# A new order of the jobs in each head of a bidirectional mLSTM mixer, with the first tile's mix in its last head

## The chip, the cores and the metric

One core of a Trainium2 chip runs the whole program. The metric is the time of one execution on the device in microseconds (us). The engines of the core are TensorE (PE in the profile; its weight loads are PEld), VectorE (DVE), ScalarE (ACT), GpSimd (POOL) and SyncE (SP), which here only issues DMAs.

## The reference

One layer of a diffusion backbone works on 128 context tokens and 1024 latent tokens of width 1024, all in float32. For the latent tokens, which this change concerns:

```python
h   = rms_norm(x, g_norm1) * (1 + sc1) + sh1
bg, cg, xg, q, k, v, og, ig, fg = split(h @ w_in)        # 4 head groups of 128 columns in each kind
conv_out = bg * (conv3(cg * xg) + conv_b)                # short convolution in grid rows of 64
hm  = mlstm(q, k, v, ig, fg) + flip(mlstm(flip(...)))    # 4 heads, two directions, states in and out
ml_out = rms_norm(hm) * g_mlstm * sigmoid(og)
x   = x + ga1 * (concat([conv_out, ml_out]) @ w_out)
h2  = rms_norm(x, g_norm2) * (1 + sc2) + sh2
x   = x + ga2 * peer(h2)    # 8 heads, each token takes 16 of 16384 experts a head: rows u and v
y   = rms_norm(x, g_final)
```

`peer` scores the token against two sets of 128 keys, picks 16 experts in each of 8 heads, takes the dot product of the token with each expert's row `u`, weighs it (softmax times GELU) and sums the rows `v`. The context tokens go through the same layer with their own conditioning.

## The kernel before

The tokens lie in 9 tiles of 128, tile 0 being the context. Four stages follow one another, each a block at whose end the engines meet: modulation, context (the whole mixer of tile 0 and the choice of its experts), `mixer_stage` (L893, tiles 1 to 8, one head after the other) and `peer_stage` (L1336, the experts of tiles 1 to 8, one tile after the other, a gather of a 1 MB row pair for each of 1024 picks).

**Mixer, one head.** PE works through a list of jobs, `BODY` (L855). Each writes 1024 columns into one of two PSUM regions, taken in turn (`region_of`, L861: the job's index modulo 2), and must wait until the job before it in that region has been read (`take`, `region_free`). Jobs are: turns of k and v to token order (`ktok`, `vtok`), the scores `s`, per direction d the spread gate rows `u0`/`u1` and `a0`/`a1`, the outer products `kv0`/`kv1`, the numerators `num0`/`num1`, the turn `hT` of the normed sum, and seven projections of 16 matmuls of 512 columns each (L1042): `og`, `cg`, `xg`, `bg` for this head, `k`, `q`, `v` for the next one. Head 0 has no `og` and `cg`, head 3 no `k`, `q`, `v`.

ACT reads most regions (L1139), and `exps(d)` (L1152) turns `u` into weights and scales k with them; `divide(d)` (L1169) reads `num`. DVE has `weights(d)` (L1241, needs `exps`, `a` and the masked scores), `chain(d)` (L1252, seven dependent steps that carry the state over the tiles, reads `kv`), the product of `xg` (L1286), `combine(d)` (L1265, reads the denominators), the convolution (L1291 to L1299), the product of `bg` (L1308), the normalisation (L1316 to L1323) and the product with `hT` (L1328). `numerators(d)` on PE needs `weights(d)` and `chain(d)`.

**Context rows beside it.** DVE also works off the 256 expert rows of the context tile, 128 dot products (L1227) and then 128 accumulations into PSUM (L1231). `BESIDE` (L903) is written by hand: how many rows of each head stand at each of nine places between DVE's other steps. Its sum is 245; 10 more stand in the PEER stage's start (`BESIDE_MIX`), 1 after it. POOL gathers the rows (512 KB each) into a ring of 8 and, at the gather numbered `MASK_AFTER` of each head, masks the scores with two affine selects (L1022, L1025) that `weights(0)` waits for.

**Start of the PEER stage.** DVE writes the rows of the mixed heads to `mixed_rows`, SP stores them to HBM (`cat`), and each tile's `cat` is loaded back (L1423). PE multiplies it with `w_out` (L1507, 16 matmuls of 512 columns); DVE adds it to x, norms and modulates (`residual`, `modulate`, L1696 to L1718); PE turns it, makes query and scores of the first PEER head; DVE chooses the experts (L1623 to L1682); then POOL starts the gathers of tile 1 (L1471). For tiles 2 to 8 all this lies beside the gathers of the tile before.

Of the kernel before, what the change touches and what calls it, by code (L numbers as in the profile page):

```python
# [264 lines left out]
def context_stage(nc, ctx, t, ident, hT, gates, s, room, cx, og0, cg0):  # L265
# [11 lines left out]
    with ExitStack() as own:  # L277
# [577 lines left out]
BODY = ["ktok", "og", "vtok", "s", "u0", "a0", "cg", "kv0", "xg", "num0", "u1", "a1", "k", "kv1", "bg",  # L855
        "num1", "q", "v", "hT"]
# [36 lines left out]
def mixer_stage(nc, ctx, t, ident, hT, s, cx, wo, gfin, wo_in):  # L893
# [9 lines left out]
    BESIDE = ((22, 5, 7, 4, 4, 3, 7, 4, 13), (22, 5, 7, 4, 4, 3, 7, 7, 10), (22, 5, 7, 4, 4, 3, 7, 4, 13),  # L903
              (22, 5, 7, 4))
    MASK_AFTER = 22
    GELU_HEAD = 1
    with ExitStack() as own:
# [24 lines left out]
        region = [own.enter_context(nc.psum_tensor(f"region{r}", [P, 3 * BANK], F32)) for r in range(2)]  # L932
# [37 lines left out]
        with nc.Block() as block:  # L970
            @block.sync
            def _(sp):
# [38 lines left out]
            def _(pool):  # L1011
# [24 lines left out]
            def _(pe):  # L1036
                def project(name, head, free_at):
# [6 lines left out]
                    last.then_inc(jobs_done, 1)  # L1044

                def body(h):
# [28 lines left out]
                    def spread_rows(d):  # L1075
                        for src, name in ((neg_u, f"u{d}"), (decay, f"a{d}")):
                            take(name)
                            for a, b in ((0, BANK), (BANK, NL * P)):
                                last = nc.tensor.matmul(reg(name)[:, a:b], select[:, h], src[:, d, P + a:P + b],
# [827 lines left out]
```

## Time and profile before

| | us |
|---|---|
| median of 3 runs (lowest, highest) | 3542.92 (3541.54, 3543.36) |
| the profiled execution | 3546.86 |
| its span, first to last instruction | 3545.1 |
| mixer stage, four heads and store | 312 to 845 |
| from there to the first expert gather | 845 to 893.9 |
| gathers of the latent tiles to the end | 893.9 to 3545.1 |

A line of a timeline gives start and length in us, engine, line of the kernel and operation, output <- input, and in brackets how long the engine had been idle and what released it. The profile's mean granted TensorE clock is 0.941 of full speed, DMA engines move 372 GB/s on average.

### The profile page before, as it was taken

The page shows a single profiled execution, that of the slowest core. Times are in us where ns is not written, and L with a number is a line of the kernel's source. Part 1 is how long each engine was busy: PE and PEld are TensorE (multiplying, and loading weights), DVE is VectorE, ACT ScalarE, POOL GpSimd, SP SyncE. Part 2 cuts the span into 40 slices and gives each one's busy share as a digit, 9 for nine tenths or more (in the row PEclk, how much of TensorE's full clock was granted, in tenths as well). Part 3 has the DMA queues.
Part 4 walks back from the last instruction along what each step waited for, and adds up shares of the span by engine and source line. Part 5 has one row for each costly group of instructions (what it writes and reads, how often), then busy time and mean ns, then how long its engine had stood idle before and what let it go on. Part 6 is the DMA issues. An engine that isn't in the chain of part 4 may idle for free.

```text
span 3545.1 us, 33479 instructions
## 1 busy us (share of the span) xinstructions
PE 3002.4 (85%) x10068; PEld 1526.1 (43%) x10068; DVE 2505.7 (71%) x5976; ACT 946.6 (27%) x2420; POOL 1544.5 (44%) x1309
## 2 busy tenths in 40 slices
PE   5988789996688889888988888898888889888887
PEld 4754444443244444434443444444344434443342
DVE  3457787784777777777677777767777776677765
ACT  1212122121232222223232223223222322232322
POOL 0003675450444544445444444444444444444542
PEclk8988889997899999999999999999999999999999
DMA  8564788786999999999999999999999999999997
GB/s 353 176 193 159 272 330 298 272 297 241 373 415 410 408 419 416 400 420 420 416 406 420 411 414 408 420 415 412 417 403 414 404 417 420 402 417 420 416 414 329
DMA packets 227810, 1317.54 MB, mean 372 GB/s; under 512 B 24688, under 2 KB 44592, under 8 KB 95024
## 3 DMA queue, kind: packets, MB, share of 16 engines
q0 software_dynamic: 184320, 1208.04, 84.1%
q1 hardware_dynamic: 43312, 107.36, 8.3%
q8 instruction: 83, 1.36, 0.2%
q14 instruction: 95, 0.78, 0.1%
HBM read 1305.29 MB, written 10.01 MB: 371 GB/s over the span
## 4 chain that ended last, share of the span: by engine, by line
DVE 32%; PE 19%; DMA 16%; issue 4%; ACT 3%; DVEq 2%; POOL 1%; POOLq 0%
DMA room<-in_uv,expert 16%; DVE room L1779 15%; PE acc L1541 13%; PE mix L1507 3%; DVE wt L1692 2%; PE ps_q L1485 2%; ACT gelu L1598 2%; DVE work L1672 1%; DVE work L1676 1%; DVE picked L1679 1%; DVE ind L1640 1%; DVE ind L1633 1%; ACT diag L1604 1%; DVE work L1634 1%; DVE pos L1660 1%
## 5 line engine op out<-in xcount | busy, mean ns | idle before, releaser
L1541 PE MATMUL acc<-room,diag 128*128 128x512 f32 x4096 | 1941.2, 622 | 379.5 <-ACT diag L1604 379.4
L1471 POOL DMA_INDIRECT room<-in_uv,expert x1024 | 1242.5, 1213 | 1423.1 <-PE acc L1541 1214.0
L1779 DVE CUSTOM_DVE_ANT_0 room<-room,h 128x1024 f32<-128x1024 f32 x1024 | 1229.9, 1222 | 367.6 <-DMA room<-in_uv,expert 365.3
L1541 PEld LDWEIGHTS acc<-room,diag 128*128 128x128 f32 x4096 | 779.8, 198 | 1441.8 <-issue 1441.3
L1604 ACT ACTIVATE diag<-ident,wt 128x128 f32<-128x128 f32 x1024 | 375.8, 397 | 476.7 <-PE acc L1541 367.4
L1598 ACT ACTIVATE gelu<-dot 128x2 f32<-128x2 f32 x512 | 104.4, 204 | 1224.3 <-DVE dot L1779 1223.1
L1030 POOL DMA_INDIRECT room<-in_uv,cexpert x249 | 280.9, 1128 | 164.8 <-DVE acc L1231 88.2
L1042 PE MATMUL region<-hT_then_w_out,w 128*128 128x512 f32 x736 | 337.6, 619 | 1.9 <-ACT seen L1156 1.9
L1692 DVE SCALAR_TENSOR_TENSOR wt<-gelu,rz,ex 128x2 f32<-128x2 f32 x512 | 113.7, 222 | 264.2 <-ACT gelu L1598 264.2
L1485 PEld LDWEIGHTS ps_q<-h2T,wq 128*128 128x128 f32 x2048 | 241.4, 194 | 31.4 <-issue 31.2
L1485 PE MATMUL ps_q<-h2T,wq 128*128 128x128 f32 x2048 | 241.9, 277 | 1.2 <-ACT h2T L1580 1.2
L1042 PEld LDWEIGHTS region<-hT_then_w_out,w 128*128 128x128 f32 x736 | 145.6, 201 | 186.3 <-issue 186.3
L1227 DVE CUSTOM_DVE_ANT_0 room<-room,ch 128x1024 f32<-128x1024 f32 x128 | 153.2, 1236 | 26.3 <-DMA room<-in_uv,cexpert 24.6
L1231 DVE SCALAR_TENSOR_TENSOR acc<-room,acc 128x1024 f32<-128x1024 f32 x117 | 150.7, 1288 | 16.3 <-DMA room<-in_uv,cexpert 6.9
L1507 PE MATMUL mix<-hT_then_w_out,next_h 128*128 128x512 f32 x256 | 117.7, 605 | 8.8 <-DMA next_h<-scratch_cat 8.8
L1598 ACT ACT_TABLE_LOAD x79 | 101.4, 1283 | 1.4
L1779 DVE DVE_READ_ACCUMULATOR2_ANT dot<- 128x1 f32 x1024 | 85.0, 83 | 0.0
L1570 ACT ACT_TABLE_LOAD x64 | 82.1, 1283 | 1.2
L1507 PEld LDWEIGHTS mix<-hT_then_w_out,next_h 128*128 128x128 f32 x256 | 49.7, 194 | 71.8 <-issue 71.8
L1561 ACT COPY qs<-ps_q 128x256 f32<-128x256 f32 x64 | 23.8, 372 | 181.7 <-PE ps_q L1485 181.7
L414 POOL DMA_INDIRECT room<-in_uv,cexpert x4 | 4.0, 988 | 152.8 <-DVE cexpert L850 151.8
L454 PE MATMUL ctx_pp<-hT_then_w_out,w 128*128 128x512 f32 x160 | 69.3, 592 | 0.0
(308 smaller groups left out, 1990.8 us busy)
## 6 DMA issues: line engine op xcount, KB each, us to landing
w<-in_w_in SPq DMA_DIRECT2D x49, 512.0 KB, 4.9
room<-in_w_ada SPq DMA_DIRECT2D x12, 2048.0 KB, 17.3
room<-in_uv,expert POOLq DMA_INDIRECT x1024, 11.4
room<-in_wq SPq DMA_DIRECT2D x8, 1024.0 KB, 7.3
wq<-in_wq SPq DMA_DIRECT2D x1, 7168.0 KB, 25.7
xt<-in_x SPq DMA_DIRECT2D x9, 512.0 KB, 19.1
out_y<-x SPq DMA_DIRECT2D x9, 512.0 KB, 8.2
room<-in_w_out SPq DMA_DIRECT2D x2, 2048.0 KB, 11.6
```

The lines of the kernel that those rows point to most:

```text
L1030: nc.gpsimd.indirect_dma_start(out=ring[k % RS], out_offset=None, in_=t["uv_rows"], in_offset=bass.IndirectOffsetOnAxis(ap=s["cexpert"][:, ...
L1042: last = nc.tensor.matmul(reg(name)[:, a:b], w[:, PROJ[name], k, :], hT[:, k, P + a:P + b], start=(k == 0), stop=(k == KC - 1))
L1227: nc.vector.tensor_tensor_reduce(out=row, in0=row, in1=s["ch2"][:], scale=1.0, scalar=0.0, op0=ALU.mult, op1=ALU.add, accum_out=dot[:, k:k ...
L1231: nc.vector.scalar_tensor_tensor(out=acc[:], in0=row, scalar=wt[:, k - PICKS:k - PICKS + 1], in1=acc[:], op0=ALU.mult, op1=ALU.add).then_i ...
L1471: nc.gpsimd.indirect_dma_start(out=uv[:, k % RING, :], out_offset=None, in_=t["uv"], in_offset=bass.IndirectOffsetOnAxis(ap=expert[:, h % ...
L1485: last = nc.tensor.matmul(ps_q[:, half, :], wq[:, k, (2 * c + half) * P:(2 * c + half + 1) * P], h2T[:, k, :], start=(k == 0), stop=(k == ...
L1507: last = nc.tensor.matmul(mix[:, a * BANK:(a + 1) * BANK], cat[:, k, :], wo[:, k, a * BANK:(a + 1) * BANK], start=(k == 0), stop=(k == KC ...
L1541: last = nc.tensor.matmul(acc[i % 2][:, a * BANK:(a + 1) * BANK], diag[:, k % DIAG, :], uv[:, k % RING, D + a * BANK:D + (a + 1) * BANK], ...
L1598: nc.scalar.activation(gelu[:, h % 2, ks], dot[:, h % 2, ks], ACT.Gelu).then_inc(gelued, 1)
L1604: nc.scalar.activation(diag[:, k % DIAG, :], ident[:], ACT.Copy, scale=wt[:, h % 2, k:k + 1]).then_inc(diagonal, 1)
L1692: nc.vector.scalar_tensor_tensor(out=wt[:, h % 2, ks], in0=gelu[:, h % 2, ks], scalar=rz[:, h % 2:h % 2 + 1], in1=ex[:, h % 2, ks], op0=AL ...
L1779: last = nc.vector.tensor_tensor_reduce(out=uv[:, k % RING, 0:D], in0=uv[:, k % RING, 0:D], in1=h2[:], scale=1.0, scalar=0.0, op0=ALU.mult ...
```

## The change

PE's job order becomes ... `num0`, `k`, `a1`, `u1`, `bg`, `kv1`, `q`, `num1`, `v`, `hT`: after `num0` a projection stands between any two of the steps that hand work to another engine and back. ACT and DVE follow: ACT reads `k` and `a1` ahead of `exps(1)`, and `q` ahead of `divide(1)` after a wait for `weights(1)` (which reads the old q); DVE does the product of `bg` ahead of `chain(1)`. The rows of `BESIDE` are spread anew and sum to 256; `MASK_AFTER` is 12 in head 0 and 22 in the others.

The first tile's `cat` no longer goes through HBM: DVE writes its 128 columns of each head's two products into `cat0` also. In head 3 PE multiplies seven of its eight parts with `w_out` before and after `hT` (`mix_first`), and the last part when `hT` has been read. The gate, gain and shift vectors that its residual needs are loaded in head 3 beside it, and the gain is prepared there; the PEER stage begins with the load of x, then the query weights, and loads the vectors for the later tiles last (their gain is made after the first choice, and the gather of row 6, whose slot holds `g2`, waits for it).

```diff
-BODY = ["ktok", "og", "vtok", "s", "u0", "a0", "cg", "kv0", "xg", "num0", "u1", "a1", "k", "kv1", "bg",
-        "num1", "q", "v", "hT"]
+BODY = ["ktok", "og", "vtok", "s", "u0", "a0", "cg", "kv0", "xg", "num0", "k", "a1", "u1", "bg", "kv1", "q",
+        "num1", "v", "hT"]
...
-    BESIDE = ((22, 5, 7, 4, 4, 3, 7, 4, 13), (22, 5, 7, 4, 4, 3, 7, 7, 10), (22, 5, 7, 4, 4, 3, 7, 4, 13),
-              (22, 5, 7, 4))
-    MASK_AFTER = 22
+    BESIDE = ((12, 3, 8, 4, 15, 5, 0, 13, 4), (22, 7, 9, 4, 16, 6, 0, 12, 4), (21, 6, 8, 4, 15, 4, 0, 13, 4),
+              (20, 6, 8, 3))
+    MASK_AFTER = (12, 22, 22, 22)
...
+        mix0 = region[1][:, 0:2 * BANK]
+        cat0 = s["cat0"]
...  SyncE, at "bg" of the last head
+                            sp.wait_ge(jobs_done, job_done(h, "bg"))
+                            for a in range(2):
+                                sp.dma_start(wo[:, :, a * BANK:(a + 1) * BANK],
+                                             t["w_out"][:, :, a * BANK:(a + 1) * BANK]).then_inc(wo_in[a], 16)
+                            sp.wait_ge(ready, 2 * HEADS)
+                            for vector, v in (("gate1", 2), ("gain", 4), ("shift", 3)):
+                                sp.dma_start(cx[vector], mod_vector(t, 1, v)).then_inc(vec0_in, 16)
+                            sp.dma_start(gfin, t["g_final"].partition_broadcast(P)).then_inc(gfin_in, 16)
+                            sp.wait_ge(jobs_done, job_done(h, "num1"))
+                            sp.dma_start(cx["g2_first"], t["g_norm2"].partition_broadcast(P)).then_inc(vec0_in, 16)
...  TensorE
+                def mix_first(a, ks):
+                    for k in ks:
+                        nc.tensor.matmul(mix0[:, a * BANK:(a + 1) * BANK], cat0[:, k, :],
+                                         wo[:, k, a * BANK:(a + 1) * BANK], start=(k == 0),
+                                         stop=(k == 2 * HEADS - 1))
...
-                    spread_rows(1)
                     project_next("k")
+                    spread(decay, "a", 1)
+                    spread(neg_u, "u", 1)
+                    project_own("bg")
                     outer(1)
-                    project_own("bg")
+                    project_next("q")
                     numerators(1)
-                    project_next("q")
                     project_next("v")
+                    known = range(2 * HEADS - 1)
+                    if h == HEADS - 1:
+                        wait_evicted(pe, h, "bg")
+                        pe.wait_ge(wo_in[0], 16)
+                        mix_first(0, known)
                     pe.wait_ge(h_ready, h + 1)
...
+                    else:
+                        pe.wait_ge(wo_in[1], 16)
+                        mix_first(1, known)
+                        pe.wait_ge(cat0_ready, 2)
+                        for a in range(2):
+                            mix_first(a, [2 * HEADS - 1])
...  ScalarE
                     divide(0)
+                    evict_next("k")
+                    evict("a1", qa, tiles("a1"))
                     exps(1)
-                    evict_next("k")
+                    if h == GELU_HEAD:
+                        context_gelu()
+                    act.wait_ge(ready, 2 * h + 2)
+                    evict_next("q")
                     divide(1)
...  VectorE
-                    chain(1)
-                    beside(h, 6)
                     dve.wait_ge(jobs_done, job_done(h, "bg"))
                     dve.wait_ge(mixed_out[0], h * 16 + 16)
+                    nc.vector.tensor_tensor(cat0[:, h, :], toks("bg")[:, 0:P], y[:, 0:P], ALU.mult)
                     nc.vector.tensor_tensor(mixed[:, 0], toks("bg"), y[:], ALU.mult)\
                         .then_inc(free[region_of("bg")], 1)
+                    beside(h, 6)
+                    chain(1)
                     beside(h, 7)
                     combine(1)
...  PEER stage, SyncE
-                sp.dma_start(cat, t["cat"][0]).then_inc(cat_in, 16)
                 sp.dma_start(next_x[:], t["x"][1]).then_inc(x_in, 16)
+                sp.dma_start(wq[:, :, 0:2 * P], t["wq"][:, :, 0:2 * P]).then_inc(first_in, 16)
+                sp.dma_start(keys[:], t["keys"]).then_inc(first_in, 16)
+                sp.dma_start(wq[:, :, 2 * P:], t["wq"][:, :, 2 * P:]).then_inc(fixed_in, 16)
+                sp.dma_start(gate2[:], mod_vector(t, 0, 5)).then_inc(gate2_in, 16)
+                sp.dma_start(x1[:], t["x1c"]).then_inc(c_x1_in, 16)
                 sp.dma_start(g2, t["g_norm2"].partition_broadcast(P)).then_inc(latent_in, 16)
...
-                for quarter in range(4):
-                    pe.wait_ge(wo_in[quarter // 2], 16 + 16 * (quarter // 2))
-                    mix_quarter(0, quarter)
                 turn(0)
```

The PSUM tensors of both stages become parts of one tensor `banks`, so that the mix of the first tile outlives the mixer stage.

## Rows read from the trace of the kernel before

**Rows 1.** Busy time by stretch: heads 0 to 3, start of PEER, the rest.

```profile
core 0: us, PE busy (x) PEld busy (x) DVE busy (x) ACT busy (x) POOL busy (x), PEclk, DMA share, GB/s
312.00:452.60 140.60, 105.62 (x312) 56.25 (x312) 104.24 (x181) 27.48 (x76) 94.50 (x74) 0.82 0.82 289
452.60:594.10 141.50, 129.08 (x376) 64.34 (x376) 105.64 (x173) 33.46 (x82) 90.64 (x74) 0.91 0.83 302
594.10:733.20 139.10, 128.41 (x376) 64.06 (x376) 109.87 (x110) 31.98 (x80) 66.80 (x71) 0.92 0.78 289
733.20:841.50 108.30, 87.98 (x280) 47.55 (x280) 70.22 (x79) 28.90 (x77) 38.74 (x40) 0.85 0.68 250
841.50:893.90 52.40, 30.01 (x108) 19.25 (x108) 28.76 (x53) 3.50 (x7) 3.00 (x5) 0.73 0.75 285
893.90:3545.10 2651.20, 2268.53 (x6612) 1088.61 (x6612) 1929.07 (x4902) 758.08 (x1971) 1242.47 (x1024) 0.96 1.00 410
```

**Rows 2.** Timeline of PE, heads 0 and 1: its pauses and two projections.

```profile
363.04 0.77 PE L1100 MATMUL region<-vtok,seen 128*128 128x129 f32 x2 [16.65 <-DVE states L1258]
...
373.36 3.44 PE L1079 MATMUL region<-neg_u,select 4*128 4x512 f32 x4 [4.64 <-DVE room L1286]
381.91 3.78 PE L1079 MATMUL region<-decay,select 4*128 4x512 f32 x4 [5.11 <-ACT room L1173]
385.61 16.56 PE L1042 MATMUL region<-hT_then_w_out,w 128*128 128x512 f32 x32
...
403.80 13.90 PE L1042 MATMUL region<-hT_then_w_out,w 128*128 128x512 f32 x32
...
452.78 1.94 PE L1060 MATMUL region<-ident,kT 128*128 128x128 f32 x8 [3.18 <-DVE mixed_rows L1328]
...
513.70 3.78 PE L1079 MATMUL region<-neg_u,select 4*128 4x512 f32 x4 [2.67 <-DVE room L1286]
```

**Rows 3.** Timeline of POOL, the two selects, in head 0.

```profile
338.55 1.40 POOL L1022 TENSOR_SCALAR_AFFINE_SELECT sT_back<-room 128x1024 f32<-128x1024 f32 x1
346.22 1.48 POOL L1025 TENSOR_SCALAR_AFFINE_SELECT room<-room 128x1024 f32<-128x1024 f32 x1 [6.27 <-issue]
```

**Rows 4.** Timeline of DVE, heads 0 and 1.

```profile
347.74 0.17 DVE L1247 COPY dec<-room 128x8 f32<-128x8 f32 x1 [0.98 <-POOL room L1025]
...
423.45 0.16 DVE L1268 COPY den<-region 128x6 f32<-128x6 f32 x1
...
432.29 1.23 DVE L1323 TENSOR_TENSOR room<-room,den 128x1024 f32<-128x1024 f32 x1
...
452.55 1.22 DVE L1227 CUSTOM_DVE_ANT_0 room<-room,ch 128x1024 f32<-128x1024 f32 x1
...
485.39 0.08 DVE L1227 DVE_READ_ACCUMULATOR2_ANT c_dot<- 128x1 f32 x1
488.02 0.17 DVE L1247 COPY dec<-room 128x8 f32<-128x8 f32 x1 [2.56 <-POOL room L1025]
```

**Rows 5.** Timeline of DVE, head 2: 18 accumulated rows and the wait for the masks.

```profile
599.53 24.77 DVE L1231 SCALAR_TENSOR_TENSOR acc<-room,acc 128x1024 f32<-128x1024 f32 x18
625.76 0.17 DVE L1247 COPY dec<-room 128x8 f32<-128x8 f32 x1 [1.45 <-POOL room L1025]
```

**Rows 6.** Timeline of PE, head 3 and the mix of the first tile.

```profile
838.21 1.97 PE L1122 MATMUL region<-ident,room 128*128 128x128 f32 x8 [10.52 <-DVE room L1323]
849.00 16.96 PE L1507 MATMUL mix<-hT_then_w_out,next_h 128*128 128x512 f32 x32 [8.83 <-DMA next_h<-scratch_cat]
```

**Rows 7.** Timeline of DVE, POOL and SP around the start of PEER.

```profile
867.31 1.23 DVE L1702 TENSOR_TENSOR next_x<-next_x,next_h 128x1024 f32<-128x1024 f32 x1
...
893.88 0.94 POOL L1471 DMA_INDIRECT room<-in_uv,expert  x1 [43.11 <-DVE expert L1681]
...
845.31 0.33 SPq L1423 DMA_DIRECT2D next_h<-scratch_cat  x1
```

**Rows 8.** DMA issues of 825 to 845 us: KB each, us to landing.

```profile
hT_then_w_out<-in_w_out SPq DMA_DIRECT2D x2, 2048.0 KB, 12.7
```

More of the change, by code:

```diff
@@ L931, in mixer_stage @@
         acc = cx["acc"]
-        region = [own.enter_context(nc.psum_tensor(f"region{r}", [P, 3 * BANK], F32)) for r in range(2)]
+        region = [cx["banks"][:, 3 * r * BANK:3 * (r + 1) * BANK] for r in range(2)]
+        mix0 = region[1][:, 0:2 * BANK]
+        cat0 = s["cat0"]
+        cat0_ready, vec0_in, gfin_in = t["started"], t["x_in"][0], t["x_in"][2]
         w_in = s["w_in"]
@@ L1017, in _ @@
                     nc.gpsimd.memset(t["junk"][:, 2 + d:3 + d], 1.0).then_inc(mixed_out[d], 16)
-                starts = [sum(map(sum, BESIDE[:h])) for h in range(HEADS)]
+                mask_at = [sum(map(sum, BESIDE[:h])) + MASK_AFTER[h] for h in range(HEADS)]
                 for k in range(cx["early"], cx["begun"]):
-                    if k - MASK_AFTER in starts:
-                        wait_evicted(pool, starts.index(k - MASK_AFTER), "s")
+                    if k in mask_at:
+                        wait_evicted(pool, mask_at.index(k), "s")
                         nc.gpsimd.affine_select(out=sT_back[:], in_=sT, compare_op=ALU.is_ge, fill=0.0, base=0,
@@ L1073, in body, with spread @@
                     last.then_inc(jobs_done, 1)
[L1075 to L1079, printed above, removed]
-                                                        start=True, stop=True)
-                            last.then_inc(jobs_done, 1)
+                    def spread(src, name, d):
+                        take(f"{name}{d}")
+                        for a, b in ((0, BANK), (BANK, NL * P)):
+                            last = nc.tensor.matmul(reg(f"{name}{d}")[:, a:b], select[:, h], src[:, d, P + a:P + b],
+                                                    start=True, stop=True)
+                        last.then_inc(jobs_done, 1)
                     def outer(d):
@@ L1468, in _ @@
                                 pool.wait_ge(c_read, 2 * PICKS)
+                            if row == 6:
+                                pool.wait_ge(gained, 1)
                             if row >= RING:
@@ L1832, in build @@
                  "wt": rows[:, 15, P:2 * P],
+                 "gate1": rows[:, 1], "gain": rows[:, 2], "shift": rows[:, 3], "g2_first": rows[:, 10],
                  "rows_in": [ctx.enter_context(nc.semaphore(f"c_rows_in{j}")) for j in range(8)],
```

64 lines of the change are left out of this document (34 added, 30 removed).

## The prediction

> **What bounds the kernel now.** I read the stretches first [rows 1]. From 893.9 us to the end the DMA engines are busy 1.00 of the time at 410 GB/s: 1024 gathers, 2651.2 us, which the change leaves alone. What it touches lies ahead of that, so the question is when the first expert gather starts, now 893.88 [rows 7]. The four heads take 140.6, 141.5, 139.1 and 108.3 us with neither PE nor DVE full: head 1 has PE busy 129 and DVE 106 of 141.5. A head is thus a chain of hand-overs, and I walked along it in the timelines of PE and DVE [rows 2, 4]: PE waits 16.65 us in head 0 for `chain(0)`, then 4.64 for the product of xg, 5.11 for `divide(0)`, and 3.18 for the product of hT. After the last hT come the end of the block, the load of `cat` (8.83 us in which PE idles) and the mix, 16.96 us [rows 6].
>
> **Prices.** A projection is 16 matmuls, 13.9 us; after a pause that has taken the granted clock down to 1.2 GHz, 16.6 to 16.9 [rows 2, 6]. A context row costs DVE 1.15 us while dot products run on end and 24.77/18 = 1.38 as an accumulation [rows 4, 5]; the 22 dots at the start of head 1 took (485.4 - 452.55)/22 = 1.49 each, as DMA was late for them [rows 4]. From `combine(1)` to the end of the norming product are 433.5 - 423.45 = 10.1 us [rows 4]. I take the masks as 347.7 - 338.55 = 9.2 us of POOL, during which no gather is issued [rows 3, 4].
>
> **Head 0.** The masks go from behind the 22nd row to behind the 12th. They can then start at about 325 us instead of 338.55, so `weights(0)` starts at 334 instead of 347.74. Three rows follow instead of five, waiting for gathers as before (4.7 us from the masks to the first), and `chain(0)` ends near 347, just as xg leaves PE. The wait of 16.65 us is gone; `num0` ends at 350.5. What is late next is the product of xg: k needs its region, and DVE has 8 rows (10.2 us with one DMA wait) and the product ahead of that: k starts at 358 after a pause of 7.8, and takes 16.8, to 375. Meanwhile DVE does 4 rows, `combine(0)` and the convolution to 367.5 and 15 rows to 385; `a1` and `u1` (1.8 each) have no wait, since k covered `divide(0)`: that is the 5.11. bg ends at 392.5. DVE does `weights(1)` and 5 rows to 394 and the product of bg to 395.4; q waits for that 1 us, ends at 409, `num1` at 412.7, v at 426.5. `chain(1)` and 13 rows end at 413.3, the norm at 423.5, 4 rows at 428: hT (427.5) waits for DVE, and the head ends at **429.6 instead of 452.8: 23 us less**, with 64 rows instead of 69.
>
> **Head 1** has 80 rows instead of 69. PE runs from ktok to `num0` as before, 513.7 - 2.7 - 452.8 = 58 us [rows 2]. The masks wait for `s`, so `weights(0)` can't start before some 31.5 us into the head, as in head 2 (625.8 less its start at 594.2) [rows 1, 5]; now it is 35.4 [rows 4]. 7 rows, `chain(0)`, 9 rows and the product of xg then last until 62: k starts 4 us after `num0` and takes 16.7. 4 rows, `combine(0)`, convolution, 16 rows bring DVE to 90, `weights(1)`, 6 rows and the product of bg to 100.8; `kv1` is done at 97.2. So q waits 3.6 us, at the low clock again, to 117.5, and v ends at 134.8. DVE: `chain(1)`, 12 rows at 1.38, the norm, 4 rows, hT: **138.3 us instead of 141.5**. DVE is now the engine that is late at three places; the 11 more rows eat what the order brings.
>
> **Head 2**, 75 rows at 1.38 instead of 69: in the same way k waits 1.6 us, q 6.3, hT about 2: **139.1, as before**. The head starts at 568 and ends at 707.
>
> **Head 3** has no projections for a next head. Before, `kv1` and `chain(1)` lay beside bg; now bg comes first. From the product of xg on: three rows and `combine(0)`, `divide(0)` to 67.4 into the head, `a1` and `u1` at 1.2 GHz to 74.7, bg to 89.4, then exposed `kv1` 1.8, `chain(1)` 3, `num1` 5.5 after the pause, `combine(1)` to norm 10.3: hT starts **110.3 us into the head instead of 104.9** [rows 1, 6], at 817.3.
>
> **The first tile.** `w_out` (two loads, 12.7 us to landing [rows 8]) is issued when bg ends, 796.4: the halves land at about 807 and 811, nothing else being loaded. 7 of the 16 matmuls of the mix run behind `num1` and end before 817.3, at no cost. Behind hT (1.5 us) stand 7 more, 7 x 16.96/16 = 7.4, and the last two, 1.8. They end at 828; the block ends with them, no longer with the store, which is now covered. Then x is the first load: 3.7 us, as `cat` was landing in (845.31 to 849.00) [rows 6, 7], where before it was hidden. It is a new wait of DVE, and all of the chain stands behind it. From the sum with x to the first gather, 893.88 - 867.31 = 26.6 us [rows 7], stays. 828.3 + 3.9 + 26.6 = **858.8 instead of 893.88**. From the start of hT that is 41.5 instead of 55.7.
>
> Small parts: eight products of 128 columns (0.3 us each) on DVE, in places where it is late, 2 us, in the sums above; the wait of ACT for `weights(1)` ahead of q ends 20 us before q does, and `exps` and `divide` stand ahead of it; the row gathers that left the start of PEER lay beside the mix and cost nothing there. SP moves the vectors behind 7 MB of query weights. 11.6 MB (the former loads without cat) at the former 285 to 410 GB/s [rows 1] take 28 to 41 us against 30.5 until the first gather: what is left, 0 to 4 MB, would lengthen the DMA-bound rest by 0 to 10 us. I take 0, since before, all of it had landed 10 us ahead of the first gather. The gather of row 6 waits for a gain made from these vectors; five gathers of 1 MB ahead of it (13 us) hide that.
>
> **The sum.** 140.6 + 141.5 + 139.1 + 104.9 + 55.7 + 312.1 = 893.9 becomes 117.5 + 138.3 + 139.1 + 110.3 + 41.5 + 312.1 = 858.8. With 2651.2 us of gathers and 1.8 outside the span the profiled execution goes from 3546.9 to 3511.8; the median lies 3.9 below it: **3508 us**.
>
> **Rivals.**
> - *PE sets the pace.* DVE's rows fit between and PE never pauses for them. For: DVE is busy 106 of 141.5 us in head 1, and 11 rows more make 121. Then heads 1 and 2 take 58 + 4 projections of 13.8 + small jobs 9.7 + 4 = 127, and head 0 loses its 7.8 us pause: 11 + 12 + 8 = 31 less, but 4 of it come back as DMA: 3481. Against: the rows stand in blocks of 8 to 16 just ahead of the steps that PE needs.
> - *The rows cost their full price.* If the new order saves no wait beyond head 0, heads 1 and 2 grow by 11 x 1.24 + 6 x 1.38 = 22 us on what they take now: 141.5 and 139.1 become 155 and 147, 25 more than the walk: 3533.
> - *Gathers become the bound; slower.* In heads 0 and 1 all 144 dots run at the 1.49 us of the stretch where DMA was late, instead of 1.15: 144 x 0.34 = 49 us on DVE, which is late there; 3557. It decides from 1.15 + 35/144 = 1.39 us a row on. For: DMA share 0.82, 0.83 in these heads, which get shorter. Against: 80 rows and the weights of head 1 are 42 + 4 MB, 112 us at 410 GB/s, of 138. The Trainium skill (SBUF — State Buffer, Who interferes with whom) would have it come from another side: a DVE instruction in a two-port mode keeps GpSimd from writing the descriptors of a gather, and one with two SBUF inputs, as the dots are, contends with GpSimd instructions that read SBUF, as the masks do. No row here shows a gather that stood still for a dot.
> - *The mix isn't hidden*: `w_out` lands later than the start of hT. It has 6 us in hand; each us beyond costs one, up to 3522. In my own range.
>
> On the pauses the Trainium skill (TensorE: Matmul & The Clock Gate, HAM oscillation) says that a pause of some us throttles the array again, each time anew. By that rule the waits for k and q in heads 1 and 2 cost more than their length; the projections after a pause [rows 2] agree, and I have priced them so.
>
> **Chances.** Forecast 0.64; PE's pace 0.14; full price 0.15; gathers 0.07. The forecast's own range is 3494 to 3524 (each head 3 us, tail 4, leftover loads up to 10). With parts of both neighbours: 3487 to 3530. A run can be told from no change beyond about 0.2%, 7 us. Faster: 0.64 + 0.14 + 0.11 of the full price = 0.89; same 0.04; slower 0.07.
>
> **What would show it.** Head 0: `weights(0)` starts near 334 and no wait ahead of `num0`; a pause ahead of k. Heads 1 and 2: pauses of 2 to 6 us ahead of k and q, ended by DVE's products of xg and bg, and lengths near 138. Head 3: hT about 110 us in. Then 16 matmuls on `region` by the new lines, no cat load, and a first gather near 859. Wrong would be: heads near 127 (PE's pace), DVE waits for gathers above 40 us in sum (gathers), a wait for x or the query weights of over 5 us, or DMA busy without gathers past 859.

## The result, and the profile after

| | before | after |
|---|---|---|
| median (lowest, highest; 6 runs each) | 3542.89 (3541.54, 3544.05) | 3525.82 (3523.55, 3536.63) |
| the profiled execution | 3546.86 | 3523.55 |
| first expert gather | 893.88 [rows 7] | 871.58 |
| from there to the end | 2651.2 [rows 1] | 2650.2 |

Ratio 0.9952, 95% interval 0.994 to 0.9965: 17 us faster, where 35 were forecast (3508). Busy time by stretch of the changed kernel (heads 0 to 3 from turn to turn; then from `hT` of head 3 to the first expert gather; then the rest), columns as in [rows 1]:

```profile
core 0: us, PE busy (x) PEld busy (x) DVE busy (x) ACT busy (x) POOL busy (x), PEclk, DMA share, GB/s
313.11:437.46 124.35, 102.59 (x312) 54.59 (x313) 98.52 (x173) 27.71 (x76) 90.88 (x69) 0.86 0.88 320
437.46:584.67 147.21, 129.37 (x377) 64.73 (x377) 119.92 (x190) 33.79 (x82) 100.97 (x84) 0.92 0.89 324
584.67:723.36 138.69, 129.08 (x376) 64.32 (x377) 117.97 (x118) 32.20 (x80) 72.35 (x77) 0.93 0.84 308
723.36:830.94 107.58, 93.13 (x287) 49.08 (x287) 67.58 (x77) 29.12 (x77) 29.36 (x31) 0.89 0.61 223
830.94:871.58 40.64, 23.21 (x88) 16.73 (x89) 17.11 (x44) 3.48 (x7) 0.15 (x2) 0.72 0.78 297
871.58:3521.80 2650.22, 2262.12 (x6628) 1090.23 (x6626) 1928.45 (x4902) 758.96 (x1971) 1243.20 (x1024) 0.96 1.00 411
```

The rest did not move, so the first gather carries everything. Laid against the walk:

| | forecast | measured | off by |
|---|---|---|---|
| start of the stage | 312.1 | 313.1 | +1.0 |
| head 0 | 117.5 | 124.3 | +6.9 |
| head 1 | 138.3 | 147.2 | +8.9 |
| head 2 | 139.1 | 138.7 | -0.4 |
| head 3 up to `hT` | 110.3 | 107.6 | -2.7 |
| `hT` to the first gather | 41.5 | 40.6 | -0.9 |
| first gather | 858.8 | 871.6 | +12.8 |

Two heads miss, and head 1 is longer than before the change (147.2 against 141.5). PE's pauses there, in the timeline of PE of the changed kernel (answering to [rows 2]; projections are L1050 now):

```profile
348.37 0.46 PE L1113 MATMUL banks<-vtok,seen 128*128 128x129 f32 x2 [0.95 <-DVE states L1286]
360.19 16.11 PE L1050 MATMUL banks<-hT_then_w_out,w 128*128 128x512 f32 x32 [8.01 <-DVE room L1314]
400.74 16.31 PE L1050 MATMUL banks<-hT_then_w_out,w 128*128 128x512 f32 x32 [5.10 <-DVE mixed_rows L1335]
...
493.75 0.46 PE L1113 MATMUL banks<-vtok,seen 128*128 128x129 f32 x2 [2.87 <-DVE states L1286]
506.12 16.53 PE L1050 MATMUL banks<-hT_then_w_out,w 128*128 128x512 f32 x32 [6.91 <-DVE room L1314]
547.36 13.97 PE L1050 MATMUL banks<-hT_then_w_out,w 128*128 128x512 f32 x32 [2.02 <-DVE mixed_rows L1335]
```

The wait of 16.65 for `chain(0)` has become 0.95, and k waits 8.01 for the product of xg (7.8 forecast). From there q is the first to slip: 5.10 instead of 1. What DVE waited for, in its timeline (answering to [rows 4]; dots are L1255 now, weights L1275):

```profile
335.66 0.17 DVE L1275 COPY dec<-room 128x8 f32<-128x8 f32 x1 [0.98 <-POOL room L1033]
...
369.25 1.23 DVE L1255 CUSTOM_DVE_ANT_0 room<-room,ch 128x1024 f32<-128x1024 f32 x1
...
382.09 1.23 DVE L1255 CUSTOM_DVE_ANT_0 room<-room,ch 128x1024 f32<-128x1024 f32 x1 [2.44 <-DMA room<-in_uv,cexpert]
...
390.93 0.17 DVE L1275 COPY dec<-room 128x8 f32<-128x8 f32 x1
...
473.40 0.17 DVE L1275 COPY dec<-room 128x8 f32<-128x8 f32 x1 [2.53 <-POOL room L1033]
...
477.88 1.23 DVE L1255 CUSTOM_DVE_ANT_0 room<-room,ch 128x1024 f32<-128x1024 f32 x1 [1.86 <-DMA room<-in_uv,cexpert]
...
482.47 1.23 DVE L1255 CUSTOM_DVE_ANT_0 room<-room,ch 128x1024 f32<-128x1024 f32 x1 [3.35 <-DMA room<-in_uv,cexpert]
```

The 15 rows from 369.25 to 390.93 took 21.7 us, not 17.5, and `weights(0)` of head 1 started 473.40 - 437.46 = 35.9 us into the head, not 31.5. Each wait names a gathered row. The timeline of POOL over the dots, where a gather is issued:

```profile
371.59 1.99 POOL L1038 DMA_INDIRECT room<-in_uv,cexpert  x1 [0.30 <-issue]
373.88 1.98 POOL L1038 DMA_INDIRECT room<-in_uv,cexpert  x1 [0.30 <-issue]
376.17 1.99 POOL L1038 DMA_INDIRECT room<-in_uv,cexpert  x1 [0.30 <-issue]
378.46 1.98 POOL L1038 DMA_INDIRECT room<-in_uv,cexpert  x1 [0.30 <-issue]
380.75 0.94 POOL L1038 DMA_INDIRECT room<-in_uv,cexpert  x1 [0.30 <-issue]
...
464.09 1.10 POOL L1030 TENSOR_SCALAR_AFFINE_SELECT sT_back<-room 128x1024 f32<-128x1024 f32 x1
472.28 1.09 POOL L1033 TENSOR_SCALAR_AFFINE_SELECT room<-room 128x1024 f32<-128x1024 f32 x1 [7.09 <-issue]
```

A gather costs POOL 0.94 us, but while DVE runs one dot behind another it costs up to 1.99, and the next begins 2.29 us after it: two dots of 1.147. Once DVE stands (379.6 to 382.1, waiting for the row) it is 0.94 again. POOL then issues more slowly (2.29 us) than DVE reads (1.15), and the ring of 8 runs dry. The masks of head 1 stand in POOL's order behind these gathers, and so come late as well. Between its two selects POOL idles 7.09 us: there the kernel has a `drain`, and the second select begins only when the gathers already issued have landed. In head 0 the last of them was issued at 324.51 and landed at 333.4, and the second select began at 333.87. In all 52 pairs of selects of the 13 traces it began 0.4 to 3.5 us behind that landing, after 5.0 to 10.8 us of idling, so most of the price of the masks is this wait. No run takes the `drain` out. Of the 132 gathers issued up to the last dot, 41 took over 1.5 us, the mean being 1.30. The kernel before has the same in its own trace (42 of 132, mean 1.29). The first of these three lines stands beside `weights(1)` (L1249, from 389.00), which has two operands in SBUF as a dot has, the other two beside dots:

```profile
389.23 1.80 POOL L1030 DMA_INDIRECT room<-in_uv,cexpert  x1 [0.30 <-issue]
391.34 1.97 POOL L1030 DMA_INDIRECT room<-in_uv,cexpert  x1 [0.30 <-issue]
393.61 1.99 POOL L1030 DMA_INDIRECT room<-in_uv,cexpert  x1 [0.30 <-issue]
```

The end of the mixer, in the timelines of PE, DVE and POOL of the changed kernel (answering to [rows 6] and [rows 7]):

```profile
820.55 6.17 PE L1056 MATMUL banks<-hT_then_w_out,wg 128*128 128x512 f32 x14
830.94 1.09 PE L1142 MATMUL banks<-ident,room 128*128 128x128 f32 x8 [4.21 <-DVE room L1352]
831.87 9.59 PE L1056 MATMUL banks<-hT_then_w_out,wg 128*128 128x512 f32 x18
...
845.57 1.22 DVE L1741 TENSOR_TENSOR next_x<-next_x,next_h 128x1024 f32<-128x1024 f32 x1 [2.42 <-DMA next_x<-in_x]
...
871.58 0.95 POOL L1513 DMA_INDIRECT room<-in_uv,expert  x1 [29.69 <-DVE expert L1719]
```

Seven matmuls of the mix (14 records) lie ahead of `hT`, nine behind it in 9.6 us; no `cat` load is left. The sum waits for x, and the first gather follows 26.0 us behind it. A little earlier than that gather, at 867.59, PE stood 5.62 us waiting for the query weights of the second PEER head, and the last vector landed at about 875; neither held up the first gather or the rest (2650.2).

### The profile page after: what moved, and what is told of

Read it like the earlier page. It is cut to its first block, busy times and chain, and to the rows that moved or that the text cites. A ratio compares the mean times of both kernels' runs of the same rounds, so it can differ in the third digit from the quotient of the medians.

```text
span 3521.8 us, 33491 instructions
## 1 busy us (share of the span) xinstructions
PE 2992.5 (85%) x10068; PEld 1525.2 (43%) x10068; DVE 2507.5 (71%) x5985; ACT 948.5 (27%) x2420; POOL 1545.3 (44%) x1309
## 4 chain that ended last, share of the span: by engine, by line
DVE 31%; PE 18%; DMA 17%; issue 4%; ACT 3%; DVEq 2%; POOL 1%; POOLq 0%
DMA room<-in_uv,expert 17%; DVE room L1820 15%; PE banks L1579 7%; PE acc L1579 6%; PE banks L1548 3%; DVE wt L1730 2%; ACT gelu L1636 2%; PE banks L1527 2%; DVE work L1714 1%; DVE work L1710 1%; DVE picked L1717 1%; DVE ind L1678 1%; DVE ind L1671 1%; ACT diag L1642 1%; DVE pos L1698 1%
## 5 line engine op out<-in xcount | busy, mean ns | idle before, releaser
L1579 PE MATMUL acc<-room,diag 128*128 128x512 f32 x2048 | 960.1, 617 | 197.2 <-ACT diag L1642 197.0
L1579 PE MATMUL banks<-room,diag 128*128 128x512 f32 x2048 | 972.1, 624 | 181.8 <-ACT diag L1642 181.8
L1579 PEld LDWEIGHTS banks<-room,diag 128*128 128x128 f32 x2048 | 392.1, 199 | 711.0 <-issue 710.9
L1579 PEld LDWEIGHTS acc<-room,diag 128*128 128x128 f32 x2048 | 386.8, 197 | 722.4 <-issue 722.2
L1636 ACT ACTIVATE gelu<-dot 128x2 f32<-128x2 f32 x512 | 104.4, 204 | 1209.6 <-DVE dot L1820 1208.7
L1050 PE MATMUL banks<-hT_then_w_out,w 128*128 128x512 f32 x736 | 342.9, 627 | 28.6 <-DVE room L1314 15.8
L1527 PEld LDWEIGHTS banks<-h2T,wq 128*128 128x128 f32 x2048 | 243.5, 195 | 37.0 <-issue 31.1
L1527 PE MATMUL banks<-h2T,wq 128*128 128x128 f32 x2048 | 244.0, 279 | 6.8 <-DMA wq<-in_wq 5.6
L1050 PEld LDWEIGHTS banks<-hT_then_w_out,w 128*128 128x128 f32 x736 | 147.1, 203 | 215.6 <-issue 215.6
L1255 DVE CUSTOM_DVE_ANT_0 room<-room,ch 128x1024 f32<-128x1024 f32 x128 | 153.8, 1243 | 31.4 <-DMA room<-in_uv,cexpert 29.9
L1548 PE MATMUL banks<-hT_then_w_out,next_h 128*128 128x512 f32 x224 | 100.7, 593 | 0.0
L1599 ACT COPY qs<-banks 128x256 f32<-128x256 f32 x64 | 23.8, 372 | 182.8 <-PE banks L1527 182.8
```

The source lines that it names most:

```text
L1050: last = nc.tensor.matmul(reg(name)[:, a:b], w[:, PROJ[name], k, :], hT[:, k, P + a:P + b], start=(k == 0), stop=(k == KC - 1))
L1255: nc.vector.tensor_tensor_reduce(out=row, in0=row, in1=s["ch2"][:], scale=1.0, scalar=0.0, op0=ALU.mult, op1=ALU.add, accum_out=dot[:, k:k ...
L1527: last = nc.tensor.matmul(ps_q[:, half, :], wq[:, k, (2 * c + half) * P:(2 * c + half + 1) * P], h2T[:, k, :], start=(k == 0), stop=(k == ...
L1548: last = nc.tensor.matmul(mix[:, a * BANK:(a + 1) * BANK], cat[:, k, :], wo[:, k, a * BANK:(a + 1) * BANK], start=(k == 0), stop=(k == KC ...
L1579: last = nc.tensor.matmul(acc[i % 2][:, a * BANK:(a + 1) * BANK], diag[:, k % DIAG, :], uv[:, k % RING, D + a * BANK:D + (a + 1) * BANK], ...
L1636: nc.scalar.activation(gelu[:, h % 2, ks], dot[:, h % 2, ks], ACT.Gelu).then_inc(gelued, 1)
```

## The experiments

**Theory A:** DVE's dots, with two operands in SBUF, hold up POOL's gathers; that is the whole excess of heads 0 and 1. **Rival B:** the row reads are short of DMA bandwidth there, whatever POOL does. **Rival C:** the order of DVE's rows is wrong, whatever the gathers do. All runs together (ratios to the kernel before on the same chip; us of the profiled execution; "long" counts gathers over 1.5 us of the 131 or 132 up to the last dot, "waits" sums DVE's waits for gathered rows):

| run | ratio (95%) | heads 0, 1, 2 | to `hT` | tail | first gather | long | waits |
|---|---|---|---|---|---|---|---|
| before | 1 | 140.7, 141.5, 139.1 | 104.8 | 55.7 | 893.9 | 42 | 31.5 |
| after | 0.9952 (0.994, 0.9965) | 124.3, 147.2, 138.7 | 107.6 | 40.6 | 871.6 | 41 | 33.6 |
| e1 | 0.9959 (0.9947, 0.9971) | 126.2, 146.5, 138.0 | 107.6 | 41.0 | 875.8 | 46 | 34.6 |
| e2 | 0.9915 (0.9902, 0.9928) | 119.7, 141.3, 138.7 | 107.8 | 41.1 | 862.1 | 1 | 21.3 |
| e3 | 0.9977 (0.9969, 0.9986) | 135.6, 136.4, 138.9 | 104.4 | 53.3 | 879.9 | 0 | 22.5 |
| e4 | 0.9971 (0.996, 0.9982) | 138.4, 142.6, 138.6 | 107.2 | 38.7 | 877.2 | 49 | 31.1 |
| e5 | 0.9897 (0.9882, 0.9912) | 115.8, 137.5, 133.6 | 110.3 | 41.0 | 850.8 | 43 | 31.1 |
| e6 | 0.9864 (0.9849, 0.9879) | 108.6, 131.6, 137.1 | 109.3 | 41.0 | 840.6 | 0 | 21.4 |
| e7 | 0.9941 (0.9927, 0.9955) | 130.0, 141.1, 138.0 | 109.5 | 39.1 | 870.8 | 48 | 33.0 |
| e8 | 0.9984 (0.9974, 0.9994) | 135.4, 148.1, 138.2 | 107.1 | 40.5 | 884.6 | 42 | 34.1 |
| e9 | 0.9883 (0.9869, 0.9897) | 114.8, 134.4, 138.2 | 107.5 | 39.1 | 845.2 | 0 | 21.0 |
| e10 | 0.9849 (0.9837, 0.9862) | 107.2, 129.3, 128.2 | 106.0 | 47.6 | 833.3 | 1 | 19.7 |
| e11 | 0.9852 (0.9836, 0.9868) | 108.7, 131.9, 129.2 | 110.1 | 42.1 | 834.0 | 2 | 20.9 |

The stage starts anywhere between 311.2 and 316.5 us, and the same head with the same code differs by 1 to 4 us (e10 and e11, which are the same code up to the last gathers of the mixer, differ by 2.6 in head 1 and 4.1 in head 3, with the mean granted clock at 0.96 and 0.95, 0.90 and 0.86). A head of a single trace says no more than that.

**e1, the changed kernel again**, beside e2 to e4.

> The changed kernel unaltered, on the chip and beside the runs of the other three, as their measure. Both theories expect its profile to repeat: first expert gather near 872 us, heads of about 124, 147, 139 us, and hT of head 3 108 us into that head.

It stands where it stood (0.9959), and its trace shows the same two heads long.

**e2, the dots' vector in PSUM.** The accumulator in PSUM is idle during the dots; it holds the vector until the accumulations begin. DMA traffic, rows and order stay.

```diff
-                nc.vector.memset(acc[:], 0.0)
+                nc.vector.tensor_copy(acc[:], s["ch2"][:])
...
                         if k == PICKS:
+                            nc.vector.memset(acc[:], 0.0)
...
-                            nc.vector.tensor_tensor_reduce(out=row, in0=row, in1=s["ch2"][:], ...
+                            nc.vector.tensor_tensor_reduce(out=row, in0=row, in1=acc[:], ...
```

> The changed kernel, but the dot products of the context rows read the token vector from the idle PSUM accumulator instead of SBUF, so each has one SBUF input, not two. Theory A (a dot with two SBUF inputs holds up GpSimd, so gathers take up to 1.99 us instead of 0.94 and the rows come late in heads 0 and 1): the gathers of the dot phase fall from a mean of 1.30 us to about 0.95, DVE's DMA waits there from 30 us to under 15, heads 0 and 1 lose 6 to 15 us together, time about 3512 to 3518. Theory B (the rows are late because the 16 DMA engines are full when bunched rows and weights meet): gather issue times may change, but waits and time stay, 3523 to 3527. Theory C (DVE is just out of time, its own instructions sum too high): the same or, if a PSUM operand makes a dot slower, longer.

POOL's timeline at the same place, DVE's dots running:

```profile
438.17 0.94 POOL L1038 DMA_INDIRECT room<-in_uv,cexpert  x1 [0.30 <-issue]
439.41 0.93 POOL L1038 DMA_INDIRECT room<-in_uv,cexpert  x1 [0.30 <-issue]
440.65 0.94 POOL L1038 DMA_INDIRECT room<-in_uv,cexpert  x1 [0.30 <-issue]
441.89 0.94 POOL L1038 DMA_INDIRECT room<-in_uv,cexpert  x1 [0.30 <-issue]
...
463.44 1.09 POOL L1033 TENSOR_SCALAR_AFFINE_SELECT room<-room 128x1024 f32<-128x1024 f32 x1 [8.38 <-issue]
```

The mean gather is 0.95 us instead of 1.30 and DVE waits 12 us less. The masks of head 1 end, and `weights(0)` starts, 464.56 - 433.19 = 31.4 us into the head: the 31.5 of the forecast. The 15 rows of head 0, in DVE's timeline, take 386.07 - 368.52 = 17.55 us, the 17.5 of the forecast:

```profile
368.52 1.22 DVE L1258 CUSTOM_DVE_ANT_0 room<-room,acc 128x1024 f32<-128x1024 f32 x1
...
386.07 0.08 DVE L1258 DVE_READ_ACCUMULATOR2_ANT c_dot<- 128x1 f32 x1
```

Heads 0 and 1 lose 4.6 and 5.9 us, 10.5 of their excess of 15.8 (11.7 against e1). Theory A thus holds for some two thirds of the excess, not for the whole of it, and B by itself is out, since the same bytes now come in less time. What is left of the waits is B's: up to the last dot they fell from 29.9 to 18.0 us, not under the 15 expected. DVE's timeline of e2, where rows come as the DMA engines bring them:

```profile
450.11 1.22 DVE L1258 CUSTOM_DVE_ANT_0 room<-room,acc 128x1024 f32<-128x1024 f32 x1 [0.77 <-DMA room<-in_uv,cexpert]
...
451.40 1.22 DVE L1258 CUSTOM_DVE_ANT_0 room<-room,acc 128x1024 f32<-128x1024 f32 x1
...
452.69 1.22 DVE L1258 CUSTOM_DVE_ANT_0 room<-room,acc 128x1024 f32<-128x1024 f32 x1
```

From 442 to 460 us the DMA engines are busy 0.95 of the time at 382 GB/s, and the rows come 1.29 us apart where a dot takes 1.15. A row of 0.524 MB at the 410 GB/s of [rows 1] takes 1.28 us, an estimate that fits: a long run of dots can't keep up 1.15 us a row, and the 15 rows of head 0 did so nearly because rows had landed ahead of them.

The groups of POOL, of e2 and then of the changed kernel (count, busy us, mean ns, idle before):

```profile
L1038 POOL DMA_INDIRECT room<-in_uv,cexpert x252 | 237.9, 944 | 167.4 <-DVE acc L1262 88.0 <-DVE c_dot L1258 46.5 <-issue 32.6
```

```profile
L1038 POOL DMA_INDIRECT room<-in_uv,cexpert x252 | 283.9, 1127 | 135.9 <-DVE acc L1259 81.7 <-issue 45.9 <-DVE c_dot L1255 8.2
```

46 us of POOL are gone with one operand moved. The Trainium skill (SBUF — State Buffer, Who interferes with whom) says that a DVE instruction with two SBUF inputs contends with a GpSimd instruction that reads SBUF. The trace agrees, 1.30 against 0.95 us, if a gather counts as one that reads (its row numbers lie in SBUF; no run separates that reading from the writing of descriptors). The same section reports `tensor_tensor`, with two such inputs, as not stalling a DMA; for this gather the measurement decides.

**e3, the same edit in the kernel before.**

> The same edit on the kernel before. Theory A: gathers of the dot phase at about 0.95 us here too; but the rows are less bunched and PE sets the pace, so 2 to 8 us less: 3535 to 3541. Theory B and C: 3543, within 2 us.

No gather is long here either, and heads 0 and 1 take 5 us less each. So the contention was a cost of both kernels; the change neither made nor removed it. What was wrong is that the walk took the rows without it. By the medians the edit brings 8 us here and 16 in the changed kernel (0.9959 to 0.9915); the profiles show some 10 us of the two heads in both.

**e4, the first tile's mix alone:** the changed kernel with the old job order (ACT's and DVE's too), rows and masks. Of the 11 rows that stood at the start of PEER or behind it, 4 lie in head 3 and 7 beside the query.

```diff
-BODY = [..., "num0", "k", "a1", "u1", "bg", "kv1", "q", "num1", "v", "hT"]
+BODY = [..., "num0", "u1", "a1", "k", "kv1", "bg", "num1", "q", "v", "hT"]
...
+    BESIDE = ((22, 5, 7, 4, 4, 3, 7, 4, 13), (22, 5, 7, 4, 4, 3, 7, 7, 10), (22, 5, 7, 4, 4, 3, 7, 4, 13),
+              (22, 5, 7, 4, 0, 0, 4))
+    MASK_AFTER = (22, 22, 22, 22)
```

> The old order of jobs and the old places of rows (4 of the 11 remaining rows before the product of bg in head 3, where DVE waits 11 us, 7 while PE turns and queries in the first tile), with the first tile's mix on chip. By my steps: heads as before, hT of head 3 at about 838, the tail from there 40.6 as in the changed kernel instead of 55.7, so 15 us less, about 3528. Rival: the tail only seems shorter because the new order hides it, and mix alone brings under 8 us.

The tail falls from 55.7 to 38.7 us; `hT` comes 2.4 us later into head 3. By the medians this part is 10 to 12.5 us (15 expected) of the 17.

**e7, mix and early masks in head 0**, otherwise e4, and **e8**, the changed kernel with the masks of head 0 late again:

```diff
-    BESIDE = ((22, 5, 7, 4, 4, 3, 7, 4, 13), ...
-    MASK_AFTER = (22, 22, 22, 22)
+    BESIDE = ((12, 3, 8, 4, 13, 5, 7, 4, 13), ...
+    MASK_AFTER = (12, 22, 22, 22)
```

```diff
-    BESIDE = ((12, 3, 8, 4, 15, 5, 0, 13, 4), ...
-    MASK_AFTER = (12, 22, 22, 22)
+    BESIDE = ((22, 3, 8, 4, 5, 5, 0, 13, 4), ...
+    MASK_AFTER = (22, 22, 22, 22)
```

> The old order of jobs with the mix on chip (as the run of the mix alone), and in head 0 the masks after 12 rows: 69 rows in head 0 as there, placed 12, 3, 8, 4, 13, 5, 7, 4, 13. By my step on head 0 the 16.5 us wait for chain(0) goes whatever the order of the jobs, a wait of some 6 us for the product of xg comes, so head 0 falls from 138 to 126 to 130 and the time by 8 to 12 us, to 3524 to 3527 where the changed kernel takes 3533: then the new order of jobs is worth nothing with its rows. Rival: the order is what makes room for it, and the time stays within 3 us of the mix alone.

> The changed kernel with one part undone: in head 0 the masks come after 22 rows again, which stand ahead of weights(0), and 5 instead of 15 rows after the convolution; 64 rows as before. If the masks' place makes the gain of head 0, PE waits about 16 us for chain(0) again and head 0 goes from 124 to 126 us back to 136 to 139: 10 to 14 us more than the changed kernel, about 0.3 to 0.4% of the time, close to the mix alone. If the new order of jobs makes it, head 0 stays under 130.

PE in head 0 of e8, timeline:

```profile
364.42 0.77 PE L1113 MATMUL banks<-vtok,seen 128*128 128x129 f32 x2 [14.37 <-DVE states L1286]
374.83 15.38 PE L1050 MATMUL banks<-hT_then_w_out,w 128*128 128x512 f32 x32 [5.16 <-DVE room L1314]
```

The wait for `chain(0)` is back, and head 0 with it: 135.4 instead of 124.3. The early masks, with the ten rows that pass behind them, give 8.4 us of head 0 with the old order too (138.4 to 130.0). And e7, which has the old order of jobs throughout, is as fast as the changed kernel (0.9941 against 0.9952 and 0.9959, intervals overlapping). So the new order of jobs, with its rows, gained nothing by itself: what it saves in head 0 it gives back in head 1, 147.2 against 141.1.

**e5, rows moved** away from the places where PE stood waiting for DVE (third place of heads 0 and 1: 8 to 2, 9 to 5), into head 3 and the start of PEER; ACT's gelu of the context behind `divide(1)` (not run by itself):

```diff
-    BESIDE = ((12, 3, 8, 4, 15, 5, 0, 13, 4), (22, 7, 9, 4, 16, 6, 0, 12, 4), (21, 6, 8, 4, 15, 4, 0, 13, 4),
-              (20, 6, 8, 3))
+    BESIDE = ((12, 3, 2, 4, 14, 5, 0, 13, 4), (22, 7, 5, 4, 15, 6, 0, 8, 4), (21, 6, 8, 4, 12, 4, 0, 12, 4),
+              (20, 6, 8, 3, 9, 4))
...
-    BESIDE_MIX, BESIDE_QUERY = 0, 0
+    BESIDE_MIX, BESIDE_QUERY = 0, 7
```

> The changed kernel with its context rows moved (dots still read both operands from SBUF): heads 0 to 3 get 57, 71, 71, 50 rows instead of 64, 80, 75, 37, 7 rows lie beside the first tile's turn and query, and the GELU of the context follows the square root in head 1. If DVE's lateness ahead of k, q and hT is what heads 0 to 2 lose (theory A and C alike), k and hT wait less and heads 0 to 2 lose 18 to 25 us in sum, heads 3 and tail keep their length: 12 to 20 us less than the changed kernel. If PE or DMA sets the length there (theory B), the moved rows bring under 4 us.

The pause ahead of k in head 0 is gone, head 1 takes 137.5, and the first gather comes 21 us earlier, at 0.9897, with as many long gathers as ever (43). C holds beside A: the places of the rows are worth more (0.9952 to 0.9897) than the contention (0.9959 to 0.9915). **e6** is e2 and e5 together:

> Both edits on the changed kernel: rows moved as in the run before this one, and the dots read the token vector from PSUM. Theory A: the two add up only in part, since less rows ahead of k leave less to be late; 22 to 30 us less than the changed kernel, about 3505 where the changed one takes 3533. It should be the fastest here. If only one of them counts, it equals the better one.

Heads 0 and 1 are 108.6 and 131.6: at 31.3 us less than the changed kernel in these two, the gains add up (10.5 in e2, 18.2 in e5), where I had expected them to do so only in part. **e9** has the old order of jobs with the mix on chip, the early masks, the vector in PSUM and as many rows in each head as e6, at places that suit the old order:

> The old order of jobs with everything else that helped: mix on chip, masks after 12 rows in head 0, token vector in PSUM, and the same 57, 71, 71, 50 rows in the heads, at places that suit the old order. The fastest run so far had the new order at a ratio of 0.9864. If the new order of jobs is worth something once DVE is not late (the pauses for divide(0), 4 to 6 us a head with 2 to 3 us of slow clock behind them, lie beside k in the new order), this kernel takes 8 to 20 us more, ratio 0.989 to 0.992. If the order is worth nothing even then, it stays within 4 us of it.

0.9883 against 0.9864, the intervals overlapping: 6.7 us more than e6, between the "8 to 20" and the "within 4" of the expectation. The new order may be worth some 0.2% once DVE isn't late; these runs don't tell that from nothing.

**e10, fewer rows in head 2**, five of them behind the last product of head 3:

```diff
-    ..., (21, 6, 8, 4, 12, 4, 0, 12, 4), (20, 6, 8, 3, 9, 4))
+    ..., (21, 6, 4, 4, 12, 4, 0, 11, 4), (20, 6, 8, 3, 9, 4, 0, 0, 0, 5))
...
+                        beside(h, 9)
```

> The fastest kernel so far with 5 rows fewer in head 2 (4 fewer ahead of k, 1 ahead of combine(1)) and these 5 at the end of head 3, where DVE waits 7 us for the end of the block. If the 6.6 us pause ahead of k in head 2 is DVE's lateness, head 2 goes from 137 to 130 to 132 and the time down by 4 to 7 us, ratio about 0.985; the tail keeps its 41 us. Rival: DVE at the end delays the sum with x; then the gain is lost there.

Head 2 loses 8.9 us, but the tail goes from 41.0 to 47.6, where it was to stay. Timeline of POOL at the end of the mixer:

```profile
795.31 0.94 POOL L1038 DMA_INDIRECT room<-in_uv,cexpert  x1 [0.44 <-DVE acc L1262]
803.59 0.14 POOL L1497 IOTA iota<- 128x16 f32 x1 [7.34 <-POOLq L974]
```

PE was done at 796.3 and DVE at 796.4, yet PEER's first instruction ran at 803.6. My suspicion was POOL's last gathers, issued from 791.17 to 795.31; the last landed at 801.6. **e11** leaves those four to PEER's loop:

```diff
-        cx["begun"] = min(PICKS + V_PICKS + RS, 2 * PICKS)
+        cx["begun"] = min(PICKS + V_PICKS + RS, 2 * PICKS) - 4
```

> The kernel of e10 with one number changed: the mixer's block leaves the last four gathers of context rows (issued at 791.17 to 795.31 us there) to POOL's loop in the PEER block. In e10 PE ended at 796.27 and DVE at 796.43, but the next block began at 803.57, 7.1 us later, 8.3 us after the last of these gathers was issued. Theory: a block of POOL can't end before its outstanding gathers have landed; without them the next block begins within 0.5 us of PE's end, the tail from hT to the first expert gather goes from 47.6 back to some 41 us, and the first expert gather comes 6 to 7 us earlier, near 827; ratio to the kernel before near 0.983. Rival: the end waits for something else (the mixed rows' stores, loads of SP); then the tail stays at 47 to 48 us and the ratio at 0.985. A loss would show as DVE's wait for the seven context rows in PEER, whose last four gathers now start some 5 us later; there 2 to 4 us.

POOL and DVE at the same place, timelines:

```profile
795.62 6.80 DVE L1262 SCALAR_TENSOR_TENSOR acc<-room,acc 128x1024 f32<-128x1024 f32 x5
802.79 0.14 POOL L1497 IOTA iota<- 128x16 f32 x1 [31.73 <-POOLq L974]
```

The next block begins 0.4 us after DVE's last row (795.62 + 6.80 = 802.42) and the tail is 42.1: in e10 POOL's block waited for its gathers to land, as its `drain` between the selects does. The time is not better, though (0.9852 against 0.9849, where 0.983 was expected): `hT` came 4.1 us later into head 3, at a lower clock, and head 1 took 2.6 longer. Nothing in the edit explains these, so the 5.5 us of the tail are shown and a gain of the kernel isn't. Both are at 3490 to 3492 us in the median, 51 to 54 less than the kernel before beside them and some 35 less than the changed kernel.

## Why the prediction was wrong, point by point

The direction and most steps held. The size did not: half of the forecast gain came, and the median, 3525.8, lies outside the forecast's own range of 3494 to 3524 (inside the wider one, 3487 to 3530). In the profile the miss is one term of the sum, the price of a dot row in heads 0 and 1.

- **What bounds it** held: the 2651.2 us behind the first gather became 2650.2.
- **Head 0** held up to k: `weights(0)` 22.6 us into the head (22 forecast), no wait ahead of `num0`, k after 8.0 (7.8). The 6.9 us lie behind it: the 15 rows took 4.2 more, and from the product of bg to `combine(1)` (`chain(1)` and 13 rows) it was 421.2 - 400.6 = 20.6 instead of 17.9. From there to the end of the norm 10.1, as forecast.
- **The failing step is the price of a dot row**: "A context row costs DVE 1.15 us while dot products run on end". That is DVE's share. The rows come more slowly, for two reasons: POOL, with no gap between the dots, issues a gather every 2.29 us at worst, and the DMA engines bring a row every 1.28 us at best. The 15 rows of head 0 took 21.7 / 15 = 1.45 us each. I also took "the masks wait for `s`, so `weights(0)` can't start before some 31.5 us into the head, as in head 2", where head 2 runs accumulations and POOL isn't held up. With the dots of head 1 ahead of them it was 35.9, in e2 31.4. The 1.49 us a row of the 22 dots [rows 4] was the sign of this (in e3, with the vector in PSUM, the same 22 took 1.35, so both causes are in it); I kept it for a rival and used 1.15 and 1.38 in the walk.
- **"No row here shows a gather that stood still for a dot" was wrong.** The trace of before has 42 gathers over 1.5 us, three of them above. The rule of the Trainium skill stood in the prediction, but applied to the masks; the lengths of the gathers themselves would have shown it. With the contention taken away (e2) the walk nearly comes out: 119.7, 141.3, 138.7, 107.8 and 41.1 against 117.5, 138.3, 139.1, 110.3 and 41.5. That the sums agree (548.6 against 546.7) is in part luck: heads 0 and 1 stay 2.2 and 3.0 too long, and head 3 is 2.5 too short. In head 0 of e2 the bg projection took 16.43 us, where the walk has 13.9; in head 1 DVE spent 1.9 us (538.78 to 540.69) on preparing the accumulations, 0.9 of them e2's own `memset`, which stand in no term.
- **Head 2** held (139.1, measured 138.7), **head 3** came 2.7 us earlier than forecast. **The mix** held: 41.5 forecast and 40.6 measured, with the wait for x (845.57 less 841.72, 3.9 forecast) and 26.0 from the sum to the gather (26.6). The rival "not hidden" fell. The leftover loads cost nothing. The sign "a wait for x or the query weights of over 5 us" did come, once, with PE's 5.62 us; it was no sign of a loss, since the first choice of experts had its weights by then.
- **The rival "gathers become the bound"** had the right mechanism, DVE waiting for gathers, at the wrong price and with one of its two causes: 1.49 us in all rows of heads 0 and 1 would have made 3557 (of these 144 only 128 are dots). The rows of heads 0 and 1 were late in parts only: 6.9 + 8.9 = 16 of its 49 us. Its sign, waits for gathers above 40 us in sum, did not come (33.6). "Full price" (3533) is nearer in time, but by another way: head 2 did not grow.
- **The clock** behaved as priced: k after pauses of 8.01 and 6.91 took 16.1 and 16.5 us. The q of head 1, after 2.02, took 13.97, where I had it slow; this went my way.
- **From profile to median**: I set the median 3.9 us below the profiled execution, as before; it lies 2.3 above. This is 6.2 us of the miss, and no trace shows its cause; with 12.8 from the first gather, less 1.0 from the rest, it makes up the 17.8 to within rounding.
- **Where the change's gain comes from** was argued for the whole and is now split: the mix some 10 to 12 us (e4), the early masks of head 0, with ten rows moved behind them, another 11 (e8: 0.9984 against 0.9952; e7 against e4: 0.9941 against 0.9971), which is already a little more than the 17; the new order of jobs and its rows added nothing that these runs can tell from zero.

## What to carry to other kernels

Price a row that three parts handle (POOL issues, the DMA engines bring, DVE reads) by the slowest of them in a stretch where all run on end (2.29, 1.28 and 1.15 us here), not by the busy time of one; the length of the supplier's own instructions (0.94 against 1.99 us here) shows a contention that the consumer's rows do not. Before giving a late engine more work beside another's chain, look which of its blocks stand ahead of what the chain needs: moving rows (e5) and moving one operand (e2) were each worth more than the new order of 19 jobs. And test an order without the helpers that came with it: here masks and mix carried the gain.

## What the hardware showed that I had not expected

- POOL's indirect gather takes 0.94 us to issue, and up to 1.99 while DVE runs dots with both operands in SBUF on end; with one operand in PSUM it is 0.94 beside the same dots. Other instructions of DVE with both operands in SBUF do it too: in the 13 traces 26 gathers over 1.5 us overlap no such dot, and each of these overlaps one of them (1.80 at 389.23 above). The accumulations, with one operand in PSUM all along, don't (0.94 at most behind the last dot of the changed kernel). A dot from PSUM is no slower (1.217 us in the mean against 1.243).
- Single dots are held up too: 2.00 us at 325.86 and 2.68 at 463.60 in the changed kernel, each with a select of POOL running beside it (from 325.46, from 464.09).
- However fast POOL issued them, the rows of 512 KB did not land faster than 1.26 us each over any nine that followed one another, in any of the 13 traces (1.27 in e2, whose gathers are issued 1.24 us apart).
- A `drain` and the end of a block on POOL wait for the gathers issued before them: 5.0 to 10.8 us between the two selects; 8.3 us from the last issue to the next block in e10, and 0.4 us after DVE's end in e11, where these gathers were left to the next block.
